# Reordering the opening of a two-block transformer kernel: latents first, modulation rows in pairs, the contexts' norm among the first products

## The edit

The tokens of the latents are loaded first, in rows of 512 columns; the contexts' tokens go to SP's queue behind weight units 0 and 1, and SP's first wait is for the first half of the latents. The 16 modulation rows come as eight pairs, scale row and shift row of the same tile; POOL issues pair 0 at once and the other seven behind the second half of the latents. VectorE makes coefficients tile by tile: two of the latents and one of the contexts before the reciprocal, the others each ahead of its tile's scaling. The norm of the contexts is taken apart: ScalarE squares their tiles between the latents' shifts, TensorE adds these squares up between the products of latent tiles 3 to 6, and root, reciprocal and coefficients 1 to 7 of the contexts follow behind that.

```diff
@@ sync
-            sp.wait_ge(ada["landed2"], 16)
+            sp.wait_ge(half_landed[0], 16)
...
                     if n + j == 2:
-                        sp.wait_ge(ada["landed4"], 16)
+                        sp.dma_start(X[:, :, S:T], xT[:, :, S:T]).then_inc(half_landed[0], 16)
+                        sp.wait_ge(ada["landed4"], 32)
@@ tensor, first_three
+                        if units[0] == 0 and c == 0 and 3 <= k < 7:
+                            for j in (2 * k - 6, 2 * k - 5):
+                                pe.wait_ge(n0["sq"], KC + j + 1)
+                                last = nc.tensor.matmul(bank[:, 5, 0:CTX], ones, H[:, j, S:T], start=(j == 0),
+                                                        stop=(j == KC - 1))
+                            last.then_inc(n0["sq_used"], 2)
...
-            norm_sums(n0, BOTH)
-            turn_over(9, tmp_t)
+            norm_sums(n0, LAT, (6,))
+            turn_over(7, tmp_t)
@@ scalar
-            act.dma_start(X[:, 0:4, :], xT[:, 0:4, :]).then_inc(half_landed[0], 16)
+            act.dma_start(X[:, 0:4, 0:S], xT[:, 0:4, 0:S]).then_inc(half_landed[0], 16)
...
-            act.dma_start(X[:, 4:8, :], xT[:, 4:8, :]).then_inc(half_landed[1], 16)
+            act.dma_start(X[:, 4:8, 0:S], xT[:, 4:8, 0:S]).then_inc(half_landed[1], 16)
...
-                A(SQ[:, k % 2, :], X[:, k, :], ACT.Square).then_inc(n0["sq"], 1)
+                A(SQ[:, k % 2, 0:S], X[:, k, 0:S], ACT.Square).then_inc(n0["sq"], 1)
...
+            root(n0, LAT, (6,), n0["root"], D)
...
+            for k in range(KC):
+                shifted(k, 0)
+                if 2 <= k < 6:
+                    act.wait_ge(half_landed[0], 32)
+                    for j in (2 * k - 4, 2 * k - 3):
+                        A(H[:, j, S:T], X[:, j, S:T], ACT.Square).then_inc(n0["sq"], 1)
+            act.wait_ge(n0["sq_used"], 2 * KC)
+            root(n0, CONTEXT, (5,), n0["root"], D)
+            for k in range(KC):
+                shifted(k, 1)
@@ vector
+            def coefficients(k, c):
+                if c == 0:
+                    dve.wait_ge(ada["landed%d" % (k if k < 2 else 1 + k // 2)], 16 if k < 2 else 32)
+                ada_product(KC + k, ADA_HEAD[:, KC + k, :], c)
+                ada_product(k, ADA_HEAD[:, k, :], c)
                 dve.wait_ge(ada["done"], opened[0])
+                m = MODS[:, k, c:c + 1]
+                V.tensor_tensor(m, m, par("b_ada", 2 * k + c), ALU.add).then_inc(ada["got"], 1)
+                coefs_made[k, c] = mark(V.scalar_tensor_tensor(COEF[:, SCALE1, k, c:c + 1], MODS[:, KC + k, c:c + 1],
+                                                               stat[:, 2 * k + c:2 * k + c + 1],
+                                                               norm_g(0)[:, k, c:c + 1], ALU.add, ALU.mult))
...
+            def scaled(k, c):
                 a, b, _ = BOTH[c]
+                dve.wait_ge(dve_c, coefs_made[k, c])
+                V.scalar_tensor_tensor(H[:, k, a:b], X[:, k, a:b], COEF[:, SCALE1, k, c:c + 1], rs[:, a:b],
+                                       ALU.mult, ALU.mult).then_inc(n0["scaled"], 1)
...
+            dve.wait_ge(inputs_landed, 16 * N_LOADS)
+            link(V.tensor_scalar(stat[:, 0:2 * KC], par("b_ada", 2 * KC, 2 * KC), 1.0, None, ALU.add))
             dve.wait_ge(ada["silu"], 1)
-            scales(0)
+            coefficients(0, 0)
+            coefficients(1, 0)
+            dve.wait_ge(ada["silu"], 2)
+            coefficients(0, 1)
+            dve.wait_ge(n0["root"], 1)
+            link(V.reciprocal(rs[:, 0:S], rs[:, 0:S]))
+            scaled(0, 0)
+            scaled(1, 0)
+            for k in range(2, KC):
+                coefficients(k, 0)
+                scaled(k, 0)
             dve.wait_ge(n0["root"], 2)
-            link(V.reciprocal(rs[:, :], rs[:, :]))
-            shifted_rows(0)
-            dve.wait_ge(ada["silu"], 2)
-            scales(1)
-            shifted_rows(1)
+            link(V.reciprocal(rs[:, S:T], rs[:, S:T]))
+            scaled(0, 1)
+            for k in range(1, KC):
+                coefficients(k, 1)
+                scaled(k, 1)
@@ gpsimd
+            for k in range(KC):
+                if k == 1:
+                    pool.wait_ge(half_landed[1], 16)
+                pool.dma_start(ADA_HEAD[:, k:k + KC + 1:KC, :], w_ada[:, k:k + KC + 1:KC, :]
+                               ).then_inc(ada["landed%d" % (k if k < 2 else 1 + k // 2)], 16)
```

More of the change, by code:

```diff
@@ L256, in build @@
         TMP = view(tmp_t, 0, 2, T)
-        SCALE_ROWS = ((0, 2), (2, 5), (5, 8))
         SQ5 = view(sq_t, 0, 3, S)
@@ L432, in build @@
         n0 = st("norm_0", "sq", "sq_used", "root", "scaled", "ready")
+        n0_context = dict(n0, base=KC)
         na, nb = (st(f"norm_{n}", "y_root", "xnew", "sq", "sq_used", "root", "scaled", "ready") for n in ("a", "b"))
@@ L486, in grid_cols, with shift_made @@
             return rows.rearrange("p (r w) -> p r w", w=GRID_W)[:, :, first:first + K_COLS]
+        def shift_made(k, c):
+            return KC + 1 + k - (k == 0) * (KC - 2) if c else k + 1 + (k >= 2)
         def q_blocks(b):
@@ L1527, in _ @@
             A(CS[:, 0, :], CS[:, 0, :], ACT.Silu).then_inc(ada["silu"], 1)
-            act.wait_ge(inputs_landed, 16 * N_LOADS)
             for k in range(KC):
@@ L1533, in _, with shifted @@
                     act.wait_ge(n0["sq_used"], k - 1)
-                A(SQ[:, k % 2, :], X[:, k, :], ACT.Square).then_inc(n0["sq"], 1)
+                A(SQ[:, k % 2, 0:S], X[:, k, 0:S], ACT.Square).then_inc(n0["sq"], 1)
             act.wait_ge(ada["c_ctx_landed"], 16)
             A(CS[:, 1, :], CS[:, 1, :], ACT.Silu).then_inc(ada["silu"], 1)
+            act.wait_ge(inputs_landed, 16 * N_LOADS)
             act.wait_ge(n0["sq_used"], KC)
[L1538 to L1543, removed]
+            root(n0, LAT, (6,), n0["root"], D)
+            def shifted(k, c):
+                a, b, _ = BOTH[c]
+                act.wait_ge(n0["scaled"], c * KC + k + 1)
+                act.wait_ge(ada["got"], shift_made(k, c))
+                A(H[:, k, a:b], H[:, k, a:b], ACT.Identity, bias=MODS[:, k, c:c + 1]).then_inc(n0["ready"], 1)
+            for k in range(KC):
[8 more added lines that the diff above has]
+                shifted(k, 1)
             for f in range(3):
@@ L2163, in ada_product @@
                 opened[0] += 1
[L2165 to L2170, removed]
-                dve.wait_ge(ada["done"], opened[0])
[L2172 to L2178, removed]
@@ L2180, in shifted_rows @@
-            def shifted_rows(c):
-                a, b, _ = BOTH[c]
[L2182 to L2190, removed]
+            coefs_made = {}
@@ L2275, in _ @@
             link(gate_coef(GATE3, 8, 0.5, 5))
-            dve.wait_ge(half_landed[0], 16 * 5)
+            dve.wait_ge(half_landed[0], 16 * 6)
             for g, parts in ((na, LAT), (na_context, CONTEXT)):
@@ L2632, in _ @@
         def _(pool):
[L2633 to L2641, removed]
-                pool.dma_start(ADA_HEAD[:, k:k + 4, :], w_ada[:, k:k + 4, :]).then_inc(ada["landed%d" % (3 + k // 4)], 16)
+            for k in range(KC):
[3 more added lines that the diff above has]
+                               ).then_inc(ada["landed%d" % (k if k < 2 else 1 + k // 2)], 16)
             def ada_row(r):
@@ L2669, in weight_sums @@
                 T(w[3], a12, w[1], ALU.subtract).then_inc(sums, 1)
-            pool.wait_ge(ada["landed4"], 16)
+            pool.wait_ge(ada["landed4"], 32)
             ada_row(0)
```

## The program it belongs to

```python
m  = jnp.split((jax.nn.silu(c) @ w_ada[l] + b_ada[l])[:, None, :], N_MOD, axis=-1)
mc = jnp.split(jax.nn.silu(c_ctx) @ w_ada[l] + b_ada[l], N_MOD, axis=-1)
x = _residual(x, _swiglu(_modnorm(x, g[0], m[0], m[1]), ffn1_w1[l], ffn1_w3[l], ffn1_w2[l]), g[1], m[2], HALF_STEP)
h_ctx = _residual(h_ctx, _swiglu(_modnorm(h_ctx, g[0], mc[0], mc[1]), ffn1_w1[l], ffn1_w3[l], ffn1_w2[l]), g[1], mc[2], HALF_STEP)
```

## Where the time went without the edit

| | |
|---|---|
| median of 3 executions | 2796.25 us (2794.59 to 2796.39) |
| the profiled execution, its own time | 2796.47 us |
| its span in the trace | 2794.7 us |
| VectorE, ScalarE, POOL busy, share of the span | 49%, 18%, 29% |
| mean rate of the DMA engines over the span | 83 GB/s |
| mean rate of the DMA engines, 12 to 26 us | 427 GB/s |

### Its profile

One profiled execution on the slowest core, in us unless ns is written; L12 is line 12 of the kernel. 1 busy time (PEld: TensorE's weight loads), 2 busy tenths in 40 slices (PEclk: granted clock), 3 DMA queues, 4 the chain that ended last, 5 costly groups with the idle time before them and its releaser, 6 DMA issues.

```text
span 2794.7 us, 29759 instructions
## 1 busy us (share of the span) xinstructions
PE 2736.1 (98%) x11818; PEld 1972.3 (71%) x11818; DVE 1365.4 (49%) x2513; ACT 496.6 (18%) x1085; POOL 818.3 (29%) x684
## 2 busy tenths in 40 slices
PE   8999999999999999999999999999999999999997
PEld 3655555555787378857888887695568857888873
DVE  7657556567237564325332335416573225544443
ACT  2100000003117262113010002105540001000011
POOL 1234333342223103411444440230034403444420
PEclk9999999999999999999999999999999999999998
DMA  6334333323210101221222221221012222222211
GB/s 252 113 104 138 108 111 117 96 90 118 76 38 10 62 1 60 84 99 52 91 91 81 85 86 61 80 76 48 31 46 91 82 84 83 83 91 91 91 53 68
DMA packets 52283, 232.20 MB, mean 83 GB/s; under 512 B 4273, under 2 KB 11313, under 8 KB 38705
## 3 DMA queue, kind: packets, MB, share of 16 engines
q1 hardware_dynamic: 41488, 181.69, 18.8%
q0 software_dynamic: 9072, 39.85, 4.4%
q10 hardware_dynamic: 1584, 8.75, 0.8%
HBM read 228.18 MB, written 2.10 MB: 82 GB/s over the span
## 4 chain that ended last, share of the span: by engine, by line
PE 60%; DVE 1%; ACT 1%; issue 0%; DVEq 0%; ACTq 0%
PE banks L676 41%; PE banks L601 13%; PE banks L669 2%; PE banks L1272 1%; PE banks L1191 1%; PE banks L1209 1%; PE banks L610 1%; PE banks L786 0%; PE banks L1274 0%; PE banks L1266 0%; DVE rstd L1871 0%; PE banks L1280 0%; DVE normed L1874 0%; DVE rstd L1886 0%; ACT scratch_a L1383 0%
## 5 line engine op out<-in xcount | busy, mean ns | idle before, releaser
L676 PE MATMUL banks<-big 128*128 128x256 f32 (+1 forms) x2240 | 572.2, 403 | 0.0
L2664 POOL TENSOR_TENSOR big<-weight_ring 128x512 f32<-128x512 f32 (+2 forms) x121 | 147.3, 1217 | 1330.5 <-PE banks L676 704.5
L676 PEld LDWEIGHTS banks<-big 128*128 128x128 f32 x2240 | 424.9, 190 | 112.8 <-DVE rpb_rows L1990 2.5
L676 PE MATMUL banks<-big,weight_ring 128*128 128x256 f32 (+1 forms) x1504 | 398.2, 409 | 3.3 <-DVE scratch_a L1996 2.6
L676 PEld LDWEIGHTS banks<-big,weight_ring 128*128 128x128 f32 x1504 | 285.3, 190 | 87.8 <-DVE scratch_a L1996 3.8
L676 PE MATMUL banks<-normed,weight_ring 128*128 128x256 f32 (+1 forms) x1312 | 342.5, 404 | 1.7 <-issue 0.9
L601 PE MATMUL banks<-normed,weight_ring 128*128 128x256 f32 (+2 forms) x912 | 297.3, 484 | 1.2 <-ACT normed L1401 0.6
L676 PEld LDWEIGHTS banks<-normed,weight_ring 128*128 128x128 f32 x1312 | 249.0, 190 | 69.1 <-issue 2.2
L601 PEld LDWEIGHTS banks<-normed,weight_ring 128*128 128x128 f32 (+1 forms) x912 | 168.1, 188 | 110.4 <-issue 95.0
L2665 POOL TENSOR_TENSOR big<-weight_ring 128x512 f32<-128x512 f32 (+2 forms) x146 | 217.7, 1491 | 0.0
L676 PE MATMUL banks<-normed,big 128*128 128x256 f32 (+1 forms) x840 | 203.7, 389 | 0.0
(11 more groups left out here) (457 smaller groups left out, 3354.3 us busy)
## 6 DMA issues: line engine op xcount, KB each, us to landing
weight_ring<-weights SPq DMA_DIRECT2D x144, 1024.0 KB, 4.8
rpb_rows<-w_ada POOLq DMA_DIRECT2D x28, 512.0 KB, 3.9
p_embed<-w_ada POOLq DMA_DIRECT2D x28, 512.0 KB, 3.9
weight_ring<-weights SPq DMA_DIRECT2D x16, 768.0 KB, 4.3
weight_ring<-weights SPq DMA_DIRECT2D x15, 512.0 KB, 3.4
weight_ring<-weights SPq DMA_DIRECT2D x8, 640.0 KB, 3.7
big<-w_ada POOLq DMA_DIRECT2D x2, 2048.0 KB, 8.2
residual<-xT ACTq DMA_DIRECT2D x2, 1536.0 KB, 12.2
```

Of the source, the lines that this page charges most:

```text
L676: last = nc.tensor.matmul(z, stationary(p), moving(p), start=opens and p == 0, stop=p == kp - 1, skip_group_check=True)
L2664: T(w[2], a11, a21, ALU.subtract).then_inc(sums_c, 1)
```

## Measured

New time over old: 1.0041, so close to no change.

The changed kernel takes 2807.0 us (median of 7 executions, 2804.85 to 2809.03) against 2796.23 of the kernel before on the same chip (7 executions, 2794.59 to 2796.84): a ratio of 1.0041 (95% interval 1.0031 to 1.0051), slower by 10.8 us. The forecast was 2806.0. The profiled execution took 2805.67 us with a span of 2803.8, 9.2 and 9.1 more than in the kernel before.

The account below looks back on a forecast made before the run. TensorE, busy 98% of the span, was taken as the bound. Earlier first product -2.9, VectorE's tail +10.9 and low clock +1.7 us gave +9.7, a median of 2806.0 us, range 2798.5 to 2811.5.

Parts of the forecast that it names:

- What bounds the kernel: Whole kernel: TensorE, busy 98% of the span, sets the end; opening gains or losses there carry through.
- The three terms of the sum: Opening: earlier first product -2.9 us, later resume after VectorE's tail +10.9, low clock behind the pause +1.7.
- The start of the first product: Opening: pair 1 at 24, coefficients 5.62, reciprocal 3.35, then 1.65 give 34.6 us; gain 2.9 us.
- So I take 6: Opening transfers: pair 1 of the modulation rows takes 6 us and lands at 24.
- whose bytes start near 11: SP's queue: weight units 0 and 1 start moving near 11 us, taking turns with the latents' second half.
- TensorE's stretch: TensorE, units 0 and 1: context sums add 3.4 us on the path, ending at S + 60.4.
- VectorE's tail: VectorE behind the contexts' root: TensorE resumes at S + 68.7 after idling 8 us; loss 10.9 us.
- The clock: TensorE behind the 8 us pause: clock likely low again, costing 1.7 us.
- Costed at nothing: Opening: POOL's extra issues, contexts' squares, later contexts' tokens and units 2 and 3, among others, are covered: 0 us.
- (1) Early transfers win back the tail: Opening: pair 1 lands at 18.4, S is 29.0, time 2798.7 us without the clock's loss; chance 0.13.
- (2) The tail is hidden: VectorE's tail: through 8 us sooner, leaving 3.4 us of sums against 2.9 gained, 2796.8 us; chance 0.07.
- (3) Tokens starve: Opening: tokens starve behind 8 KB rows, pair 1 needs 10.7 us, S = 40.0, time 2811.3 us; chance 0.12.

Follow-up runs that it names:

- experiment 7: Changed kernel, with SP waiting for pair 1 before weight units 0 and 1 and the contexts' tokens: 2805.17 us, ratio 1.0035 to the kernel before.
- Experiment 5: Kernel before, with eight unread 256-column products with the ones put between products of latent tiles 3 to 6: 2799.81 us, ratio 1.0013.
- Experiment 1: Changed kernel, with VectorE making context coefficients 1 to 7 ahead of its wait for the contexts' root: 2799.23 us, ratio 1.0015 to the kernel before.
- experiment 2: Changed kernel, with hidden rows of blocks 0 and 1 made ahead of modulation rows 0 and 1: 2803.94 us, ratio 1.0029 to the kernel before.
- Experiment 8: Changed kernel, with the reciprocal and tile 0's scaling put before VectorE asks for pair 1: 2800.21 us, ratio 1.0017 to the kernel before.
- experiment 3: Changed kernel with the edits of Experiment 1 and experiment 2 together: 2798.37 us, ratio 1.0012 to the kernel before.
- experiment 6: Changed kernel with experiment 4's start, context coefficients tile by tile, two row sums and modulation rows behind hidden rows 0 and 1: 2789.93 us, ratio 0.998.
- experiment 4: experiment 3 plus the reciprocal and tile 0's scaling before VectorE asks for pair 1: 2796.62 us, ratio 1.0004 to the kernel before.

## Looking back

### Why the prediction was right, point by point

**What bounds the kernel.** Right: the profiled span and block 3's first product moved together, 9.1 and 9.6 us. The three terms of the sum came out at -3.3, +11.2 and +1.7 us, where -2.9, +10.9 and +1.7 were forecast.

**The start of the first product.** The sum was right (forecast 34.6, measured 34.23), but partly by luck: two of its terms were mis-sized by 3 us each and cancelled. "The second half lands between 17 and 19, and I take 18": it landed at 14.68. "So I take 6" for pair 1: it took 9.0, up to 23.73. Everything behind pair 1 was right: 10.5 us to the first product, forecast 10.6. The DMA queues (packets, MB, share of 16 engines; q0 is POOL's, q1 SP's, q10 ACT's) show why. Four stretches of the changed kernel, 12 to 14 (both queues at work), 16 to 18 (SP's), 18 to 20 (POOL's) and 24 to 28 us (both):

```profile
q10 hardware_dynamic: 319, 0.73, 97.5%
q1 hardware_dynamic: 13, 0.11, 13.0%
...
q1 hardware_dynamic: 112, 0.79, 94.4%
...
q0 software_dynamic: 53, 0.22, 27.0%
...
q0 software_dynamic: 321, 1.25, 79.5%
q1 hardware_dynamic: 321, 0.33, 23.9%
```

Turns by packet hold where both queues are filled: 321 packets each from 24 to 28, in rows of 4 KB and of 1 KB, so the bytes stand nearly four to one. What failed is "whose bytes start near 11". SP issued the weights at 9.96, and up to 14 only 13 of their packets had moved, beside 319 of the tokens'. The same befell pair 1: issued at 14.68, it has no packet from 16 to 18, where the weights have 112, and 53 from 18 to 20. With the weights held back (experiment 7) its first packets fell into 16 to 18 and it took 5.4 us. So the weights spared the tokens and stood before pair 1.

The Trainium skill's page "DMA: Bandwidth & Descriptors" (section Latency and other measured facts) gives some 0.6 us to the first byte of a transfer issued by hardware and some 1 us for one issued by GpSimd. In this trace, with other queues full, it was about 3.5 and 4 us (issued at 9.96 and 14.68, first packets between 13.5 and 14 and between 18.5 and 19); here the measurement decides. Neither figure is a term of the sum above.

**TensorE's stretch.** Right. Tile 6's sums were forecast to end at S + 29.6, S being the first product's start; the next products start at 63.85, S + 29.6. Experiment 5 shows the 3.4 us of sums by themselves, as 3.45 in the trace. The stretch ended at 95.0, S + 60.8 for 60.4: the slow start had a clock of 0.56 for 4.70 us, 4.70 x 0.44 = 2.1 us, where 1.7 was reckoned from the earlier trace rows.

**VectorE's tail.** Right in each step: idle of 5.33 us before the reciprocal (forecast 5 to 9); context tiles 3.25 us apart (3.21); resume at S + 69.0 (68.7); pause 8.26 (8). Experiment 1 moves only work that the wait had held up, and TensorE resumes 6.27 us sooner; the pause of 8.26 us shrinks to 1.44.

**The clock.** Right in size: 4.45 x 0.38 = 1.7 us. But the reading by which it was chosen, a place between the ends by the length of the pause, was too simple, as experiment 2 shows: the size depends on how much of the low clock falls into the pause itself.

**Costed at nothing.** POOL's seven issues took 4.99 us, 0.71 each for 0.5 assumed, and were hidden. The contexts' tokens landed near 34 (forecast 33), and pairs 6 and 7 were there by 41.5, when SP went on to units 2 and 3 (forecast 40). POOL's weight sums did slow VectorE: the product of tile 7 took 2.29 us, and the small operations more than that in proportion (below). Tile 7 was scaled at 58.47, S + 24.2, and TensorE had no gap there: covered, as forecast.

**The rivals.** (1) Early transfers win back the tail: the tokens were indeed early, pair 1 late, S was 34.23 and not 29.0. Experiment 8 shows what remained of this rival: with S at 26.80 the kernel is still 0.17% slower. In its trace block 3 comes at 104.12, 1.8 us later than before, as the sum with this S gives it (-10.7 + 10.9 + 1.7). (2) The tail is hidden: it was not; experiments 3 and 6 show what it would have taken. (3) Tokens starve, pair 1 needs POOL's 10.7 us: pair 1's 9.0 us went that way, the tokens the other.

### What to carry to other kernels

When work is moved between the products of the engine that sets the end, ask what waits for its result, and list everything queued behind that wait: here 22.8 us of VectorE's context tiles (first scaling at 66.35, last at 89.14), most of which did not need the result, hung on two sums of 1 us together. Put in front of such a wait what needs nothing from it, but only as far as the first consumer can do without the first tile (experiments 4 and 6), and behind the last tile only what the next consumer is waiting for. An earlier first product is worth its microseconds only when the tail behind it moves along.

### What the runs showed that was not expected

**The price of a pause on TensorE is not a matter of its length alone.** Pauses of 0.88 and 1.44 us left the clock at 1.00. After 3.20 us the clock was 0.50 for 5.05 us and cost 2.9 us (experiment 2); after 8.25 us it was 0.62 for 4.45 us and cost 1.7 (the change). Behind the same pause the 32 passes took 8.92 us in experiment 7 and 9.31 in experiment 8, 1.75 and 2.1 more than 7.17. In the two pauses worked out in experiment 2 the clock was low for the same 6.8 to 6.9 us, and the longer pause hid more of it. What sets when it falls was not tried.

**A queue that joins late starts late.** First packets came about 3.5 to 4 us after the issue while another queue kept the DMA engines full; those of pair 1 came some 2.5 us sooner in experiment 7 (issued at 14.60, first packets just behind 16), where the queue before had run empty.

**POOL's weight sums cost VectorE's smallest operations most.** VectorE in the changed kernel, a sum of one column, a scaling and a product beside POOL's weight sums, then a sum and a scaling behind them:

```profile
50.53 1.10 DVE L2197 TENSOR_TENSOR mods<-mods,params_sb 128x1 f32<-128x1 f32 x1
52.90 1.72 DVE L2205 SCALAR_TENSOR_TENSOR normed<-residual,coefs,rstd 128x512 f32<-128x512 f32 x1
54.55 2.29 DVE L2184 CUSTOM_DVE_ANT_0 p_embed<-big,rpb_rows 128x1024 f32<-128x1024 f32 x1
...
58.15 0.16 DVE L2197 TENSOR_TENSOR mods<-mods,params_sb 128x1 f32<-128x1 f32 x1
58.47 0.75 DVE L2205 SCALAR_TENSOR_TENSOR normed<-residual,coefs,rstd 128x512 f32<-128x512 f32 x1
```

All three kinds lose about 1 us (0.94, 0.97 and, against 1.22 elsewhere, 1.07), whatever their length: it looks like a wait of one piece each, not a slower rate. POOL's own timeline fits, rough as its ends are: its four sums end at 51.61, 52.84, 54.06 and 55.76, the sum of one column at 51.63, the scaling 0.56 us behind the third and the product 1.08 behind the fourth, not far from their lengths alone. In the kernel before, the product of the earlier trace rows ends 1.09 behind a sum of POOL. So the 1 us may be no more than what was left of POOL's operation, which these few places suggest and do not show. The Trainium skill's page "SBUF — State Buffer" (section Who interferes with whom) describes VectorE's second pair of ports as shared with GpSimd, and the sharing as an exclusive lock; these ends agree with that. Here the loss was hidden behind TensorE; in the contexts' tiles, which set the end, it would probably not be, which no run tried.
